# Prompt attention: the exponential of a row in one instruction over up to 2048 keys

**Profile.** How to read it: one execution, slowest core, us unless ns; L and a number is a source line. 1 busy time by engine, 2 the same in 40 slices (tenths; PEclk the granted TensorE clock), 3 DMA queues, 4 the chain that set the end, 5 groups by cost and what they waited for, 6 DMA issues and landing times. The chain is left out here.

```text
span 3412.1 us, 51098 instructions
## 1 busy us (share of the span) xinstructions
PE 3111.9 (91%) x17260; PEld 2673.5 (78%) x17260; DVE 2066.7 (61%) x3437; ACT 1524.1 (45%) x2561; POOL 260.1 (8%) x263
## 2 busy tenths in 40 slices
PE   3999999568599999999699899999999999999997
PEld 2999999145478788888487799899899888888886
DVE  3655664534289798889466455655655655565554
ACT  2344443023288888888322343333333433333331
POOL 0000000111111111212000000100100100020001
PEclk7999999689699999999899899999999999999999
DMA  5566565899543433431787534543533633253331
GB/s 194 192 219 240 199 229 188 256 294 323 181 107 97 117 87 89 116 79 27 209 225 211 183 126 132 185 134 123 197 123 123 216 99 98 94 174 114 98 98 49
DMA packets 373366, 532.74 MB, mean 156 GB/s; under 512 B 25489, under 2 KB 305561, under 8 KB 366554
## 3 DMA queue, kind: packets, MB, share of 16 engines
q1 hardware_dynamic: 361421, 487.37, 45.6%
q0 software_dynamic: 11808, 43.79, 3.5%
HBM read 410.69 MB, written 107.95 MB: 152 GB/s over the span
## 5 line engine op out<-in xcount | busy, mean ns | idle before, releaser
L2321 PE MATMUL c_psu<-c_hT,c_up_hi 128*128 128x384 f32 (+1 forms) x2560 | 707.2, 357 | 18.4 <-ACTq L2215 18.1
L2321 PEld LDWEIGHTS c_psu<-c_hT,c_up_hi 128*128 128x128 f32 x2560 | 471.8, 188 | 62.9 <-issue 19.4
L2266 DVE TENSOR_TENSOR c_ff<-c_ff,c_psd 128x512 f32<-128x512 f32 x544 | 369.7, 685 | 246.8 <-PE c_psd L2334 244.5
L2321 PE MATMUL c_psu<-c_hT,c_up_lo 128*128 128x384 f32 (+1 forms) x1280 | 456.8, 357 | 0.0
L2207 ACT ACTIVATE c_relu<-c_psu 128x384 f32<-128x384 f32 (+1 forms) x160 | 85.4, 534 | 806.1 <-PE c_psu L2321 805.9
L2334 PE MATMUL c_psd<-c_dn_hi,c_a_hi 128*128 128x512 f32 x1088 | 424.6, 390 | 5.6 <-DVE c_ff L2266 5.6
L2334 PE MATMUL c_psd<-c_dn_hi,c_a_lo 128*128 128x512 f32 x1088 | 425.3, 391 | 0.0
L2334 PE MATMUL c_psd<-c_dn_lo,c_a_hi 128*128 128x512 f32 x1088 | 425.2, 391 | 0.0
L632 PE MATMUL p_psm<-p_whi,p_hT_hi 128*128 128x384 f32 (+1 forms) x952 | 323.4, 340 | 17.0 <-DVE p_wlo L525 10.0
L632 PE MATMUL p_psm<-p_whi,p_hT_lo 128*128 128x384 f32 (+1 forms) x952 | 317.9, 334 | 0.0
L632 PE MATMUL p_psm<-p_wlo,p_hT_hi 128*128 128x384 f32 (+1 forms) x952 | 313.8, 330 | 0.0
(11 more groups left out here) (231 smaller groups left out, 5337.8 us busy)
## 6 DMA issues: line engine op xcount, KB each, us to landing
c_up_raw<-in_w_up_dram SPq DMA_DIRECT2D x80, 1024.0 KB
c_dn_raw<-in_w_down_dram SPq DMA_DIRECT2D x80, 1024.0 KB
p_raw<-in_w_in_dram SPq DMA_DIRECT2D x24, 1536.0 KB, 7.4
s_krows<-in_cache_k_dram SPq DMA_DIRECT2D x16, 1536.0 KB, 6.9
s_vrows<-in_cache_v_dram POOLq DMA_DIRECT2D x16, 1536.0 KB, 7.7
o_wm<-in_w_mod_dram SPq DMA_DIRECT2D x16, 1024.0 KB, 7.4
q_split<-p_split SPq DMA_DIRECT2D x34, 384.0 KB, 2.3
k_split<-p_split SPq DMA_DIRECT2D x34, 384.0 KB, 2.4
```

Source lines behind the costliest of these rows:

```text
L2266: dve.tensor_tensor(out, out, ps_d[bank_of(u, p, wide)][:], ALU.add).then_inc(dn_free, 1)
L2321: done = pe.matmul(ps_u[g][:, 0:rows], w[p][:, k, f], x[:, k, 0:rows], start=begin, stop=end)
```

**Starting point.**

- median of 3 runs: 3416.54 us (3405.84 to 3420.26)
- the profiled execution's span: 3412.1 us
- mean granted TensorE clock: 0.956
- TensorE busy (matmul): 3111.9 us, 91%
- VectorE busy: 2066.7 us, 61%
- ScalarE busy: 1524.1 us, 45%
- exponentials (line 1216): 288 instructions, 258.3 us, first and last start at 929.5 and 1612.1 us
- reads of their totals (line 1216): 288 instructions, about 0.19 us each
- copies to `pT_hi`, 128x512 (line 1224): 480 instructions, 249.7 us

**Computes.**

```python
s = einsum('bqhd,bkhd->bhqk', q, k) * HEAD_DIM ** -0.5
s = s + fq[..., :, None] - fk[..., None, :]        # cumulative log forget gates
mask = k_pos[None, :] <= q_pos[:, None]
p = softmax(where(mask, s, -inf), axis=-1)
out = einsum('bhqk,bkhd->bqhd', p, v)
```

**Change tried.**

`PIECE`, the widest exponential, goes from 1024 to 2048 columns:

```diff
@@ -908,7 +908,7 @@
 QB = 4
 NB = QT // QB
 WIDE = 512
-PIECE = 1024
+PIECE = 2048
```

**Forecast.** The prediction took TensorE to set the pace in the prompt attention, with ScalarE's work hidden. Its terms, +7 - 4 - 1, made about +2 us, giving 3418 us, between 3403 and 3429 us.

**After the run.** The kernel needs nearly the same time, 0.28% more.

The kernel after takes 3424.97 us (median of 20 runs, 3415.72 to 3435.80), the kernel before 3416.26 us (20 runs): a ratio of 1.0028, with a 95% interval of 1.0017 to 1.0039. The change costs about 9 us (6 to 13 by the interval).

A forecast was written before the change was run, and what follows sets the result against it.

The forecast's parts named there:

- The work removed from ScalarE is worth nothing: Prompt attention: ScalarE loses 96 of 288 exponentials, 47 us of work, none of it standing on TensorE's way.
- The 47 us: ScalarE's predicted relief in the prompt attention: 96 removed second pieces at 0.5 us each, fixed part plus read of total.
- Most of the extra delay is absorbed by the stripes that run ahead: Transposed tiles' copies run three turns ahead in three banks, absorbing most of 0.1 to 0.85 us extra delay.
- The keys' copy behind row 9 comes 0.2 us later, 2 us in all, and the divisors' copy behind row 11 0.42 us later, 5 us in all: Two ScalarE copies without slack, once per head, delayed by 256 and 512 more columns: the +7 us term.
- The turned inverse comes earlier, which takes away a wait of 4.4 us: Behind row 11, the inverse skips the second piece's queue, comes about 0.5 us earlier, removing the 4.4 us spread wait.
- Minus 1: Last term of the sum +7 - 4 - 1: 1 us faster, with no place in the kernel named.
- The strongest way to slower: Every long exponential's extra hold passes to TensorE: 45 us, giving 3462 us; slower by over 0.5% had chance 0.07.
- a term of 4 us: The -4 in the sum: the wait for the spread of the turned inverse, 4.4 us, taken away.

**Why the prediction was right in its range and wrong in its sum.**

The cause of the measured +9 us is the order of ScalarE's instructions at two places of each head. There a copy that TensorE waits for stands directly behind an exponential that the change made longer. TensorE sets the pace in the attention (55.5 of 56 us busy), so what it waits more is lost: two heads take 56.16 and 56.06 us before and 56.71 and 56.72 us after, and the attention 672.1 and 680.1 us. With only those two of the eight long rows taken whole the kernel took 3424.49 us, ratio 1.0026, all of the loss; with the six others whole it took 3416.67 us, ratio 1.0004, none of it.

- "The work removed from ScalarE is worth nothing": right. ScalarE lost 96 exponentials and 96 reads of totals (28 and 19 us as their rows add up), and with the six other rows whole the time did not fall. The 47 us were too high as a relief: neighbours on ScalarE overlap by about 0.1 us, and its busy time fell by 21.5 us in all. That did not matter, as it was off the path. (With every exponential at the end of its step, two pieces took 3433.12 us and whole ones 3425.89 us; whether the work counts in that order stays open.)
- "Most of the extra delay is absorbed by the stripes that run ahead": right, for exponentials of up to 2.0 us.
- "The keys' copy behind row 9 comes 0.2 us later, 2 us in all, and the divisors' copy behind row 11 0.42 us later, 5 us in all": right in place and size. The steps in the trace are 0.19 and 0.43 us per head. The Trainium skill, in "ScalarE: Activation LUTs", section "Rules for kernel authors", budgets about 0.3 us and 0.83 ns per element for an instruction of this kind, from which an estimate for row 11's 512 more columns is 0.42 us; the trace agrees (1.14 and 1.57 us, 0.43 apart).
- "The turned inverse comes earlier, which takes away a wait of 4.4 us": this step failed, twice over. The inverse did come earlier, by 0.64 us from TensorE's matmul that turns it. But it then has to be spread over the partitions by GpSimd, and GpSimd was busy with its multiply of 1.28 us, which the divisors' copy releases; the spread began only as that ended, 0.6 us after the inverse was there (1028.69 and 1028.08 us), and TensorE's matmul behind it came only 0.07 us earlier. And the 4.4 us were not there to win. They were idle time of the weight load's row (PEld), which at this matmul (line 1410) is idle for 0.36 us even where nothing is waited for, against 0.44 us in the mean of the ten waits for the spread. The matmul starts 0.31 to 0.33 us after the one before it in the first case and 0.32 to 0.40 us in the second, so there was under 0.1 us a head to win, about 1 us in all. The sum should have stopped at +7: 3416.5 + 7 = 3423.5 us. The attention itself grew by 8.0 us.
- "Minus 1" for good measure had no row of its own, and nothing in the traces answers to it.
- The strongest way to slower, 45 us by every long exponential's hold passing to TensorE: did not occur. The six rows which hold 3840 of the 4608 moved columns cost nothing.

The forecast of 3418 us (3403 to 3429) held the 3425 us only because the range was wide enough for a term of 4 us that was not there. That width came from the scatter of the runs and not from a doubt about that term, so the hit was in part luck.

A simple reading of the mechanism was also tested, and the first tries failed. With the divisors' copy moved ahead of row 11's exponential the kernel still took 3423.32 us. The copy released GpSimd's multiply earlier, and VectorE's last step on the inverses, 0.15 us alone, was stuck in it for 1.20 us; TensorE then waited 0.59 us for that step instead of for the copy. With the multiply held back until after that step, the time was 3411.03 us (ratio to before 0.9989, 0.9975 to 1.0003). So the place behind row 11 is the larger part of the cause (0.43 of the 0.62 us a head), and the change owes that part to what stands behind the exponential and not to its width alone. This last kernel also ends the 0.43 us that TensorE waited at that place before the change, so it does not measure the change's loss by itself. Whether this order is better than the kernel before can't be said from these runs: the interval reaches 1.0003, and the two heads timed are 0.08 us shorter on average by the trace, about 1 us in twelve. What is left behind row 9 (0.19 us a head) was not taken away by itself; its share is read from the traces, and from the kernel with row 11 alone whole, where it is absent.

**What to carry to other kernels.**

When an instruction is made longer on an engine that is not the bottleneck, look up in its list what stands directly behind each instance, and how much slack the bottleneck has for that result; here two of eight instances carried the whole cost. Do not take idle time in the row of the weight loads for time to be won: at one matmul it was there, 0.36 us, without any wait. Nor is it always free: ahead of two matmuls of scores such waits of 0.38 and 0.39 us put TensorE 0.41 and 0.27 us behind, and the row of the matmuls showed none. Compare the time from one matmul to the same one a head later. And before moving a copy earlier, ask what it releases: the work that follows it will start earlier too and may collide with something on the path.

**What the runs showed of the hardware.**

GpSimd held VectorE up. A VectorE tensor_tensor of 128x4 with both inputs in SBUF took 1.20 us where it began 0.10 us after a GpSimd tensor_tensor of 1.28 us, and 0.29 us where 0.27 us of one were left; in both cases it ended with it. A VectorE instruction with an input in PSUM ran at its usual 0.74 us inside that second multiply, and another at its usual 0.68 us partly inside. The kernel before had one such collision in eleven of its twelve heads (1.0 us in eight, 0.4 us in three), hidden because TensorE waited for nothing behind it:

```profile
1016.90 1.00 DVE L1307 TENSOR_TENSOR a_inv<-a_total 128x4 f32<-128x4 f32 x1
```

```profile
1016.60 1.28 POOL L1196 TENSOR_TENSOR a_out<-a_out,a_both 64x512 f32<-64x512 f32 x1 [19.67 <-ACT a_out L1242]
```

The Trainium skill says in "SBUF — State Buffer", section "Who interferes with whom", that a VectorE instruction with two inputs in SBUF contends with a GpSimd instruction that reads SBUF; it calls the port pair that they share an exclusive lock, and says that the order of issue decides who blocks. The runs here agree where GpSimd was first, with the numbers above and with the 0.15 us of the step once the multiply was held back. No run here shows GpSimd held up by VectorE.
